# Extra products on TensorE where two stages of a transformer kernel end

**Profiler page.** How to read it: one execution, slowest core, us unless ns; L and a number is a source line. 1 busy time by engine, 2 the same in 40 slices (tenths; PEclk the granted TensorE clock), 3 DMA queues, 4 the chain that set the end, 5 groups by cost and what they waited for, 6 DMA issues and landing times. The chain is left out here.

```text
span 2285.7 us, 45770 instructions
## 1 busy us (share of the span) xinstructions
PE 2228.9 (98%) x18056; PEld 2095.2 (92%) x18056; DVE 1627.2 (71%) x3097; ACT 1040.5 (46%) x1694; POOL 107.5 (5%) x46
## 2 busy tenths in 40 slices
PE   7999999999999998999899998999999999999998
PEld 7999789999999887999889988999999999888887
DVE  5665768764875575876586576699789975777776
ACT  5444455443544455544363344444444444333333
POOL 0000000000000000000000000088200000000000
PEclk9999999999999998999999999999999999999999
DMA  5563534564456442556332225445444445555554
GB/s 194 174 202 129 175 119 157 175 201 141 167 176 199 138 149 68 182 187 213 120 129 68 83 75 203 148 159 179 147 143 140 139 157 176 193 193 191 189 191 154
DMA packets 99627, 361.08 MB, mean 158 GB/s; under 512 B 11496, under 2 KB 15736, under 8 KB 99328
## 3 DMA queue, kind: packets, MB, share of 16 engines
q1 hardware_dynamic: 99456, 358.65, 46.6%
HBM read 357.55 MB, written 1.05 MB: 157 GB/s over the span
## 5 line engine op out<-in xcount | busy, mean ns | idle before, releaser
L985 DVE TENSOR_TENSOR w_lo<-ring,w_hi 128x1024 fp32r<-128x1024 f32 (+1 forms) x304 | 397.0, 1308 | 214.7 <-ACT w_hi L781 214.1
L781 ACT ACTIVATE w_hi<-ring 128x1024 fp32r<-128x1024 f32 (+1 forms) x304 | 340.7, 1125 | 365.9 <-PE ps L468 333.7
L468 PE MATMUL ps<-x_hi,w_hi 128*128 128x272 f32 (+1 forms) x1568 | 453.9, 289 | 0.9 <-issue 0.3
L468 PE MATMUL ps<-x_hi,w_lo 128*128 128x272 f32 (+1 forms) x1568 | 449.5, 287 | 0.0
L468 PE MATMUL ps<-x_lo,w_hi 128*128 128x272 f32 (+1 forms) x1568 | 448.1, 286 | 0.0
L468 PEld LDWEIGHTS ps<-x_hi,w_hi 128*128 128x128 f32 x1568 | 295.2, 188 | 3.3 <-issue 1.3
L468 PEld LDWEIGHTS ps<-x_lo,w_hi 128*128 128x128 f32 x1568 | 295.8, 189 | 0.1
L468 PEld LDWEIGHTS ps<-x_hi,w_lo 128*128 128x128 f32 x1568 | 295.1, 188 | 0.0
L243 ACT ACTIVATE v_gated_hi<-ring 128x1024 fp32r<-128x1024 f32 x128 | 135.8, 1062 | 213.6 <-PE ps L3132 213.6
L2873 PE MATMUL ps<-tok_hi,u_mid_hi 128*128 128x256 f32 x704 | 204.5, 290 | 0.0
L468 PE MATMUL ps<-hidden_hi,w_hi 128*128 128x272 f32 (+1 forms) x704 | 201.4, 286 | 0.0
(11 more groups left out here) (499 smaller groups left out, 5130.3 us busy)
## 6 DMA issues: line engine op xcount, KB each, us to landing
ring<-in_gate_up SPq DMA_DIRECT2D x176, 512.0 KB, 3.4
ring<-in_peer_v SPq DMA_DIRECT2D x128, 512.0 KB, 3.2
ring<-in_down SPq DMA_DIRECT2D x64, 704.0 KB, 4.1
ring<-in_peer_u_mid SPq DMA_DIRECT2D x88, 512.0 KB, 3.2
ring<-in_w_in SPq DMA_DIRECT2D x46, 512.0 KB, 3.2
ring<-in_peer_u_early SPq DMA_DIRECT2D x40, 512.0 KB, 3.2
ring<-in_project SPq DMA_DIRECT2D x32, 512.0 KB, 4.0
ring<-in_na_qk SPq DMA_DIRECT2D x16, 512.0 KB, 4.2
```

Of the source, the lines that this page charges most:

```text
L468: mm = nc.tensor.matmul(ps[:, bank, 0:ntok], parts[left][:, slot, t * P:(t + 1) * P], rhs[right][:, k, 0:ntok], start=start and n == 0, st ...
L781: A.activation(parts[0][:, n % SLOTS, 0:width[n]], ring[:, n % SLOTS, 0:width[n]], ACT.Copy).then_inc(hi_done.sem, 1)
L985: V.tensor_tensor(parts[1][:, n % SLOTS, 0:width[n]], ring[:, n % SLOTS, 0:width[n]], parts[0][:, n % SLOTS, 0:width[n]].bitcast(F32), ALU ...
```

**Old kernel.**

- median time of 3 runs: 2287.96 us (2287.33 to 2291.81)
- the profiled execution's own time: 2287.46 us
- its span: 2285.7 us
- mean granted TensorE clock: 0.99 of full
- TensorE busy (products): 2228.9 us, 98%
- VectorE busy: 1627.2 us, 71%
- ScalarE busy: 1040.5 us, 46%

**Computes.**

```python
def first_block(x, ...):
    ...
        f2 = swiglu(rmsnorm(h, g[4]), ffn_w_gate[i, 1], ffn_w_up[i, 1], ffn_w_down[i, 1])
        h = h + FFN_RES * rmsnorm(f2, g[5])
    return h[:, N_META:]

def second_block(x, ...):
        h = _rmsnorm(x, norm1_g[l])
        z = h @ w_in[l]
        ...
        y_rw = _rwkv7(z_rw, ...)
        y_ml = _mlstm(z_ml, ...)
        gate = jax.nn.sigmoid((z_gate + gate_b[l]).astype(F32))...
        merged = gate[:, :, 0, :] * (y_rw @ p_rw[l]) + gate[:, :, 1, :] * (y_ml @ p_ml[l])
        x = x + merged @ w_out[l]
        x = x + _peer(_rmsnorm(x, norm2_g[l]), ...)
    return _rmsnorm(x, final_g)
```

**Change tried.** The last feed-forward layer now ends with three calls of `keep_busy`, 24 products, where it had none; the other layers keep their one call. In the input product's stage, eight products of ones with ones into bank 3 follow the last of the 47 slots, which has no tile of its own. Both additions stand behind all other TensorE work of their block and ahead of the barrier that ends it.

```diff
                 y_sum(b + 1)
-                if n < 3:
+                for _ in range(1 if n < 3 else 3):
                     keep_busy()
...
                 for name in PE_AT.get(slot, ()):
                     phase(name)
+                if slot == N_SLOTS - 1:
+                    for _ in range(8):
+                        nc.tensor.matmul(ps[:, 3, 0:P], ones[:, :], ones[:, :], start=True, stop=True)
```

**Estimate beforehand.** The prediction took TensorE to bound the kernel at both places, except inside the two gaps. Likeliest case: 2.3 us lost and 1.2 gained, 1 us slower, 2289 us, between 2285 and 2291.6 us.

**Outcome.** The kernel needs nearly the same time, 0.16% more.

The changed kernel takes 2292.46 us (median of 20 runs, 2288.47 to 2296.21). The kernel before, run beside it, takes 2289.19 us (20 runs, 2283.89 to 2292.66). The ratio is 1.0016 with a 95% interval of 1.0009 to 1.0022: slower by 3.3 us, about a sixth of a per cent, and clear of the noise. Single runs of either kernel differ by up to 9 us, more than the change is worth.

A forecast was written before the change was run, and what follows sets the result against it.

The forecast's parts named there:

- the first end's loss: Between last feed-forward layer and input product: 1.5 to 3.1 us net lost if the barrier waits; 2.3 in the sum.
- the second end: Between gate tiles and projections: barrier costs 0.3 to 0.5 us, about 2.5 us idle probably keeps the clock, 1.2 gained net.
- The barrier waits for TensorE: At both block ends the barrier waits for the added products, 7 in 10; otherwise about 3 us gained together, 2285 us.
- The delay at the first end: After the last feed-forward layer: VectorE and the first product start some 3.1 us later, with about 3.5 us idle remaining.
- A full clock would give back about 1.6 us: Behind each gap the clock is 0.50 for about 3.3 us; staying full would give back about 1.6 us each time.
- The strongest way to slower: Barrier waits and clock falls behind both gaps anyway: 3.1 and 0.5 us lost, nothing given back, 2291.6 us.

The follow-up runs named there:

- the first four experiments: Against the kernel before (2286.66 us): only the 24 products, 2290.47 us; only the eight behind the gate tiles, 2286.95; eight instead of 24, 2287.49; 48, 2294.73.

**Why the prediction was wrong.**

The main cause, outright: the engines meet in a barrier at the end of each block, and the barrier waits for TensorE's products to end. With the 24 useless products VectorE waits 4.17 us there instead of 1.36, which puts off all that follows by 2.81 us; with the eight behind the gate tiles ScalarE waits 0.66 us instead of 0.27. That is 3.20 us beside the 3.27 us by which the medians differ, and the granted clock, for whose sake one might accept it, gives none of it back in these traces. The forecast had 1 us of loss. The step that failed is the gain that it set against the first end's loss, 1.2 us at the second end; with the loss of 0.39 us found there it makes 1.6 us of the difference, and the first end, taken 0.5 us too small, most of the rest.

- *The barrier waits for TensorE, with 7 chances in 10.* Right, and shown by the dose. With eight products there, which end before VectorE's reciprocal, VectorE's wait was 1.36 us; with 24, 4.17; with 48, 9.53, and the kernel took 8.1 us longer than before, near the 8.2 us that the wait alone gives. VectorE started 1.11 us behind the last product with 24 and with 48. With the 24 alone the kernel took 2290.47 us beside 2286.66 before, at a mean granted clock no lower than before (0.9914 and 0.9909), so a lower clock is not what cost the time. The Trainium skill, "PSUM — Partial Sum Buffer", section "Engine vs sequencer instructions", says that a semaphore increment on a nop that trails a matmul doesn't tell that the matmul has completed, and that a drain does wait until the engine is idle. The 1.11 us behind the last product agree with a barrier of the second kind; no run here shows which instruction does the waiting.
- *The delay at the first end: 3.1 us, with 1.5 to 3.1 us left as the net loss where a full clock might give back half of it; the sum took 2.3.* The delay was 2.81 us, a little less. The net was mis-sized by what I took for the clock, 0.5 us too little loss: TensorE still waited 3.33 us behind its extra work, and the clock then fell to 0.50 just as the useful products began, so nothing came back. From the sum of squares that ends the old block to the first product of the third row of the new h the kernel before took 11.37 us and the changed kernel 14.23: at that point the loss is 2.86 us.
- *The second end: 0.3 to 0.5 us lost to the barrier, a full clock behind 2.5 us of idle time, 1.2 us gained net.* This is the step that failed. The barrier's part was right (0.39 us), and so was the wait that is left (2.64 us), but the clock fell to 0.50 behind it, in the changed kernel and again with the eight products behind the gate tiles alone (2286.95 us beside 2286.66). There was no gain of 1.2 us to set against the first end's loss. The prediction had no row for the clock behind a wait of that length. The two traces show that 2.64 and 2.65 us of idle time did not keep the clock; why it fell behind them stays open.
- *A full clock would give back about 1.6 us.* Right in size, where it does happen: with eight products ahead of the barrier and eight behind it, so that no wait at that end was longer than 1.88 us and VectorE was not held up, the clock stayed at 1.00 and the third row stood 1.45 us nearer to the sum of squares than before the change. The kernel took 2286.11 us beside 2288.42, with an interval that holds no change, so a shorter time is not shown. What holds up the other engines is where the products end, not their number alone: sixteen, eight on each side of the barrier, left VectorE's wait at 1.36 us, since the ones behind it are done while TensorE would wait anyway.
- *The strongest way to slower, 3.6 us, 2291.6 us.* That is what happened: both barriers lengthened, nothing given back, 3.3 us measured. Yet the time, 2292.46 us, lies above even that, because the kernel before measured 2289.19 us over 20 runs, 1.2 us above the median of three (2287.96) from which the sum started; with executions up to 9 us apart, the range had no room for that. From 2287.96 the same 3.3 us would have led to 2291.2.

What stays open: the two profiled executions differ by 6.9 us in span, of which the barriers explain 3.2. A part is the half clock falling behind different waits, as the last section shows; about 1 us arises in the last stage, and its cause is open. The 20 runs of each kernel, not the two traces, give the size of the effect.

**What to carry to other kernels.**

Work that only keeps an engine busy was free ahead of a meeting of the engines only where it ended before the last other engine arrived; each microsecond beyond went into the time nearly in full (8.2 us of wait, 8.1 us of time). Look first for the engine that arrives last, size the filler to end before it, and put the rest behind the meeting, where the engine would wait for its inputs anyhow; here that kept the clock, without a gain in time that the runs could show. Filler that leaves a wait of 2.6 to 4.1 us had no use here; judge it by the granted clock of the products behind, not by how much idle time it covers.

**What the runs showed of the hardware.**

I had not expected waits of the same length to be followed by either clock. The first two rows are from one and the same wait, the kernel before and then the kernel after (timeline, sixteen products behind 3.03 us of idle time); the third is from the kernel after, followed by its granted clock; at the same place the kernel before waited 1.69 us, and its granted clock is in the last row:

```profile
1190.47 0.68 PE L1633 MATMUL ps<-a_hat,a_gate 64*64 64x64 f32 x16 [3.03 <-DVE zs L2197]
```

```profile
1193.36 1.12 PE L1633 MATMUL ps<-a_hat,a_gate 64*64 64x64 f32 x16 [3.03 <-DVE zs L2200]
...
1438.53 0.53 PE L2583 MATMUL ps<-x_q_hi,project_hi 128*128 128x256 f32 x1 [1.82 <-DVE project_lo L2692]
```

```profile
1440.00:1442.00 2.00, 2.00 (x9) 1.82 (x9) 1.36 (x2) 0.61 (x1) 0.00 (x0) 0.50 0.57 221
```

```profile
1436.00:1438.00 2.00, 2.00 (x16) 1.92 (x16) 1.43 (x2) 0.54 (x1) 0.00 (x0) 1.00 0.58 229
```

The same sixteen products take 0.68 us in one execution and 1.12 in the other, and even 1.82 us of idle time was followed by 0.50, while 1.88 us, with eight products on each side of the barrier, was followed by 1.00. The Trainium skill, "TensorE: Matmul & The Clock Gate", section "What's actually happening", says that activity is watched in a window that is free-running and doesn't reset when the kernel starts, so that the point at which the level changes varies. These rows agree with that; they don't prove it.

The spread of executions goes with the clock too. Of the 27 executions of the kernel before that ran beside the first four experiments, the eight with a mean granted clock of 0.990 have a median of 2288.55 us, the fourteen with 0.991 2286.43 us, and the five with 0.992 2285.47 us. That does not show that the clock is the only cause.
